# Attention units on TensorE: one unit's values ahead of the next unit's scores

**Trace summary.** The page is one execution under the profiler, slowest core; times in us unless marked ns, Lnnn a source line. Parts: engine busy times, 40 slices in busy tenths (PEclk is TensorE's granted clock), DMA queues, the critical chain, the costliest instruction groups (busy, mean ns, idle before and its releaser), DMA issues.

```text
span 1302.2 us, 18174 instructions
## 1 busy us (share of the span) xinstructions
PE 1296.9 (100%) x7332; PEld 1102.5 (85%) x7332; DVE 895.2 (69%) x1032; ACT 707.5 (54%) x976; POOL 87.2 (7%) x77
## 2 busy tenths in 40 slices
PE   9999999999999999999999999999999999999999
PEld 7888888987788888888888999888888889998887
DVE  6576556697978755547767567855776766587575
ACT  6464445568746544435766544544467665444451
POOL 0000000000001000000252000000002610000000
PEclk9999999999999999999999999999999999999999
DMA  9685637542376866644655543466666564345562
GB/s 341 212 300 173 203 109 243 159 130 82 129 260 209 276 186 187 190 148 149 204 181 184 172 143 118 146 195 181 191 193 224 166 209 146 111 136 159 178 193 82
DMA packets 64963, 234.42 MB, mean 180 GB/s; under 512 B 7664, under 2 KB 7792, under 8 KB 64752
## 3 DMA queue, kind: packets, MB, share of 16 engines
q1 hardware_dynamic: 62064, 224.42, 53.7%
q10 hardware_dynamic: 2816, 8.84, 1.9%
HBM read 232.19 MB, written 1.05 MB: 179 GB/s over the span
## 4 chain that ended last, share of the span: by engine, by line
PE 94%; DVE 3%; ACT 1%; issue 0%; DMA 0%; POOL 0%; another core or an unknown queue 0%; ACTq 0%; DVEq 0%; POOLq 0%
PE psum L1952 24%; PE psum L1973 23%; PE psum L1953 23%; PE psum L1958 5%; PE psum L2020 5%; PE psum L2005 5%; PE psum L1959 5%; PE psum L2153 2%; PE psum L2407 1%; DVE w_lo L1205 1%; PE psum L2253 1%; PE psum L2393 0%; PE psum L2170 0%; DMA raw<-weights 0%; DVE scores_max L1383 0%
## 5 line engine op out<-in xcount | busy, mean ns | idle before, releaser
L1205 DVE TENSOR_TENSOR w_lo<-raw,w_hi 128x1024 fp32r<-128x1024 f32 x219 | 265.7, 1222 | 127.5 <-ACT w_hi L624 126.0
L624 ACT ACTIVATE w_hi<-raw 128x1024 fp32r<-128x1024 f32 x219 | 230.1, 1055 | 139.7 <-PE psum L1973 105.0
L1952 PE MATMUL psum<-w_hi,x_hi 128*128 128x512 f32 x552 | 217.8, 395 | 0.0
L1953 PE MATMUL psum<-w_hi,x_lo 128*128 128x512 f32 x552 | 214.7, 389 | 0.0
L1205 DVE TENSOR_TENSOR y_lo<-raw,y_hi 128x1024 fp32r<-128x1024 f32 x139 | 168.9, 1221 | 60.7 <-ACT y_hi L624 60.0
L624 ACT ACTIVATE y_hi<-raw 128x1024 fp32r<-128x1024 f32 x139 | 146.4, 1056 | 76.4 <-PE psum L1973 50.5
L1973 PE MATMUL psum<-w_lo,x_hi 128*128 128x512 f32 x552 | 170.1, 389 | 0.0
L1952 PE MATMUL psum<-y_hi,x_hi 128*128 128x512 f32 (+1 forms) x376 | 148.1, 394 | 0.0
L1953 PE MATMUL psum<-y_hi,x_lo 128*128 128x512 f32 (+1 forms) x376 | 146.3, 389 | 0.0
L1952 PEld LDWEIGHTS psum<-w_hi,x_hi 128*128 128x128 f32 x552 | 103.8, 188 | 22.5 <-issue 1.6
L1973 PEld LDWEIGHTS psum<-w_lo,x_hi 128*128 128x128 f32 x552 | 103.6, 188 | 22.0 <-DVE w_lo L1205 0.7
(11 more groups left out here) (219 smaller groups left out, 2286.7 us busy)
## 6 DMA issues: line engine op xcount, KB each, us to landing
raw<-weights SPq DMA_DIRECT2D x406, 512.0 KB, 4.1
probs<-weights SPq DMA_DIRECT2D x8, 512.0 KB, 5.3
probs_t<-weights SPq DMA_DIRECT2D x8, 512.0 KB, 5.0
arena<-gains ACTq DMA_DIRECT2D x7, 512.0 KB, 5.0
arena<-gate_bias ACTq DMA_DIRECT2D x2, 1536.0 KB, 7.4
norm<-x_feat SPq DMA_DIRECT2D x4, 256.0 KB, 5.1
res<-x SPq DMA_DIRECT2D x2, 512.0 KB, 9.0
arena<-lru_w ACTq DMA_DIRECT2D x1, 1024.0 KB, 5.5
```

The costliest lines, as they stand in the source:

```text
L624: act.activation(slot(t)[0], raw_place(t), ACT.Copy).then_inc(hi_ready, 1)
L1205: dve.tensor_tensor(lo, raw_place(t), hi.bitcast(F32), ALU.subtract).then_inc(lo_ready, 1)
L1952: pe.matmul(out_, l_hi, r_hi, start=start, stop=False, skip_group_check=skip)
L1953: pe.matmul(out_, l_lo, r_hi, start=False, stop=False, skip_group_check=skip)
```

**Timings so far.**

| | us |
|---|---|
| median of 3 runs (lowest, highest) | 1304.58 (1303.57, 1304.84) |
| the profiled execution | 1303.98 |
| its span in the profile | 1302.2 |
| TensorE matmul busy | 1296.9 (100% of the span) |
| VectorE busy | 895.2 (69%) |
| ScalarE busy | 707.5 (54%) |
| GpSimd busy | 87.2 (7%) |

**Computes.**

```python
# mixer
scores = jnp.einsum('bnqhgd,bnshd->bhgnqs', qb, kb).astype(jnp.float32) * (HEAD_DIM ** -0.5)
...
probs = jax.nn.softmax(jnp.concatenate([scores, sink], axis=-1), axis=-1)[..., :-1]
out = jnp.einsum('bhgnqs,bnshd->bnqhgd', probs.astype(v.dtype), vb)
...
# hybrid layer: MLA, and each dilated group
s = jnp.einsum('bhqc,bhkc->bhqk', qblk.astype(jnp.float32), kf) * scale
s = jnp.where(kpos[None, :] <= qpos[:, None], s, -jnp.inf)
p = jax.nn.softmax(s, axis=-1)
return jnp.einsum('bhqk,bhkc->bhqc', p, vf)
...
s = jnp.einsum('bdhnqc,bdhnkc->bdhnqk', qs, kw) * scale + bias
lse = jax.nn.logsumexp(s, axis=-1)
p = jnp.exp(s - lse[..., None])
o = jnp.einsum('bdhnqk,bdhnkc->bdhnqc', p, vw)
```

**Patch.** In the mixer and in both hybrid layers the order of two steps behind tile 0 of a chunk is swapped: the values of unit u-1 are issued first, then the scores of unit u. Nothing else is touched. The first unit of each group has no values in front of it, and the last unit's values have no scores behind them.

```diff
@@ -2311,10 +2311,10 @@
                         ins.then_inc(qk_turned, 1)
+                    if q == 0 and 1 <= u <= len(UNITS1):
+                        values1(u - 1)
                     if q == 0 and 0 <= u < len(UNITS1):
                         unit_scores()
-                    if q == 0 and 1 <= u <= len(UNITS1):
-                        values1(u - 1)
...
@@ -2468,14 +2468,14 @@
+                        if q == 0 and 1 <= u <= UNITS_LAYER:
+                            unit_values(u - 1)
                         if q == 0 and 0 <= u < UNITS_LAYER:
                             if u:
                                 probs_read(At(UB + u, l, UNITS_LAYER))
                             else:
                                 pe.wait_ge(mla_copied, At(4, l, 4))
                             scores(u, unit_items(u))
-                        if q == 0 and 1 <= u <= UNITS_LAYER:
-                            unit_values(u - 1)
```

**Forecast.** The prediction took TensorE to bound the kernel where the change acts. One stall of 0.3 us in the mixer, with nothing gained, on top of 1304.6 us gave 1304.9 us, range 1302.8 to 1307.2.

**Outcome.** The edit hardly moved the run time (+0.19%).

The changed kernel takes 1307.05 us (median of 16 runs, 1306.54 to 1308.51) against 1304.56 us in 16 runs of the kernel before: a ratio of 1.0019, interval [1.0013, 1.0026]. It is slower by 2.5 us, which is little but clear of the noise, as the whole interval lies above 1. The prediction was 1304.9 us with a range up to 1307.2.

The account below looks back on a forecast made before the run.

Parts of the forecast that it names:

- a sum of +0.3 us: Whole kernel: one stall of 0.3 us in the mixer's fourth unit, nothing gained from earlier values.
- the swap is free on TensorE, and free in the hybrid layers: No matmul added or removed; hybrid layer's second unit has 3.6 us of slack against a 1.09 us shift, no stall.
- The stall of 0.3 us at the mixer's fourth unit (unit 3): Mixer, fourth unit's transposes: slack 0.77 us against scores 1.08 us later, so TensorE stalls 0.3 us.
- the unit which already waits 0.2 us for its probabilities (unit 4): Mixer: its mask is held up by other VectorE work, not by its scores, so it should not move.
- slack has to be checked at the transposes alone: Each unit but a layer's first: softmax gets about 1.1 us less; the cost is read from slack at its transposes.
- The strongest way to the other side: Later masks push weight splitting; 21 units each give back half of 1.1 us: +11.5, 1316.1 us; slower at all: 0.11.

Follow-up runs that it names:

- the control: The kernel before with one VectorE operation (1.22 us, the recurrence's second input gate) moved behind the copy of unit 2's probabilities: 1304.76 us, ratio 1.0000.

**Why the time fell inside the range and the account was wrong.**

**The main cause.** The change made the kernel 2.5 us slower (1304.56 to 1307.05 us) because three softmaxes in the mixer that start later push one chain of in-order VectorE and ScalarE work that has almost no slack against TensorE. Swapping only those three places, of 21, took 1307.20 us; swapping only the 16 places of the hybrid layers took 1304.46 us, against 1304.71 for the kernel before beside them. The forecast was no measurable change, by a sum of +0.3 us. That 1307.05 us still lies under the range's end of 1307.2 is luck: the range was wide enough, and the sum had about an eighth of the loss.

**How the chain works.** Units are counted from 0, and how far a place lies behind the kernel before is counted from the first scores in the mixer. A unit's scores start later by the length of the values now in front of them, 1.0 us, and so does its mask, the first VectorE step of its softmax.
- Unit 1's later softmax holds ScalarE up, which then empties a pair of PSUM banks later; TensorE waits 0.74 us for them where it did not wait before, and is 0.86 us behind.
- Unit 2's mask is then 0.86 + 1.01 = 1.87 us behind. From there to the copy of unit 2's probabilities VectorE takes 12.34 us before and 12.35 after; the one pause of over 0.1 us, 1.1 us long in both, is for ScalarE's part of the same softmax. So the copy is 1.88 us behind too, TensorE waits 1.16 us for it, and is 1.83 us behind.
- Unit 3's scores stand behind values again, and its mask is 1.83 + 1.02 us behind, less 0.08 us that it had to spare: 2.77 us.
- From that mask to unit 4's mask VectorE takes 15.87 us (316.67 to 332.54 before, 319.16 to 335.03 after), and from there to unit 4's transposes it is 7.68 and 7.67 us. The lag passes through whole, and TensorE reaches the mixer's last values 2.75 us behind.
- Units 4 and 5 add nothing: in either order their masks start after their scores have ended, because VectorE's queue has other work first.

The 2.75 us are of single traces; the medians differ by 2.5. The changed kernel's profile shows 3.4 us more span; its further wait of 0.7 us ahead of the second hybrid layer's attention also stands, with 0.8 us, in the profile with the swap in the hybrid layers alone, whose time was not longer. No run took the wait for the PSUM banks away, or swapped one unit alone, so how the loss divides among the three units is read from the traces.

**That the swap is free on TensorE, and free in the hybrid layers: right.** Matmul busy time stayed at 1296.9 us. Slack, the time between the end of a unit's softmax and TensorE's transposes of it, was 3.6 us at the second unit of the first hybrid layer; it shrank to 2.4 and no wait came.

**The stall of 0.3 us at the mixer's fourth unit (unit 3): the right place, nearly the right size (0.22 us more lag there), and a small part of the loss.** It was found by setting the 1.08 us shift against 0.77 us of slack at that unit's own transposes. In the changed kernel TensorE was already 1.83 us behind at that unit's values and scores.

**That the unit which already waits 0.2 us for its probabilities (unit 4) would not move, since other VectorE work holds its mask: this step failed.** Other work does hold its mask, but that VectorE work itself stands behind unit 3's mask in the queue, 15.86 to 15.88 us in every run. Its wait grew from 0.15 to 0.82 us. Its mask was not held up by its own scores, but by those of the unit before.

**That slack has to be checked at the transposes alone: this step failed, and with the one above it is what the sum lacked.** Two other things of ScalarE and VectorE wait in the same queues behind the softmax and are wanted by TensorE: the emptying of PSUM banks (0.74 us) and the copy of the transposed probabilities (1.16 us, where 0.19 us was waited before). The prediction took the 0.2 us at unit 4 for the only wait for probabilities in the run; the 0.19 us for that copy, ahead of unit 3's scores, stood on the same page and showed the second place. TensorE's waits grew by 0.74, 0.97 and, at unit 4's transposes, 0.67 us; the sum of 0.3 us had none of the three, and the time grew by 2.5.

**The strongest way to the other side** named a push on the VectorE work behind the masks, with 11.5 us for all units at half their shift. The mechanism was near to what happened, though none of TensorE's matmul waits in the mixer is for split weights; the size was off, because swapping three of the 21 places alone cost as much as swapping all.

**What shows that the chain, and not TensorE's order, is the cause.** With one VectorE operation of 1.22 us moved behind the copy, and TensorE's order unchanged, the wait of 1.16 us vanished, TensorE reached the mixer's last values 1.62 us behind instead of 2.75, and the time was 1306.12 us. Unit 3's mask then came 0.67 + 1.02 - 0.08 = 1.61 us behind by the working above, and 1.61 was measured. The same move in the kernel before brought nothing (1304.76 against 1304.71 us): TensorE came to unit 3's scores 0.26 us earlier, VectorE began unit 3's mask no earlier, and the wait at unit 4 rose from 0.15 to 0.41 us. The intervals of the times leave room (that of the moved operation overlaps with the changed kernel's, and that of the control reaches down to a gain of 0.08%); the traces do not. The Trainium skill, "Perfetto Trace Analysis", § Optimizing Scalar/DVE Operations, speaks of VectorE and ScalarE that are not saturated and yet cause bubbles on other engines; the trace agrees, as VectorE is busy 69% of the span and TensorE waited 1.16 us for its copy. Its remedy there, to break up instructions, was not tried; the order of two operations was.

**What to carry to other kernels.**

When an operation on the bounding engine is delayed, follow not only its own consumer but everything that stands behind that consumer in the helper engines' queues, up to the next point where the bounding engine wants something from them. A wait of 0.2 us on an otherwise full engine can mark a place where a second chain is just as long, so it is the first place to look: here 0.19 and 0.15 us became 1.16 and 0.82. And a delay that enters a loop (scores, softmax, copy, next scores) can add up from unit to unit, as it did here over three units, until one unit's softmax is held by other work.

**What the runs showed that was not expected.**

From unit 3's mask to unit 4's transposes VectorE and ScalarE set the pace, though TensorE's matmul row is full there but for 0.15 us: 23.55 us in the kernel before (316.67 to 340.22), 23.54 in the changed one (319.16 to 342.70) and in the two kernels with the VectorE operation moved (318.40 to 341.94, 317.22 to 340.76). TensorE arrived 0.26 us early in one of them and 1.83 us late in another, and the end of the stretch followed the mask each time.
